# Three groups instead of four for the second fullest expert, and another place for the halves of the emptiest

**Profiler page.** How to read it: one execution, slowest core, us unless ns; L and a number is a source line. 1 busy time by engine, 2 the same in 40 slices (tenths; PEclk the granted TensorE clock), 3 DMA queues, 4 the chain that set the end, 5 groups by cost and what they waited for, 6 DMA issues and landing times.

```text
span 2251.6 us, 61130 instructions
## 1 busy us (share of the span) xinstructions
PE 2111.1 (94%) x28103; PEld 1425.1 (63%) x28103; DVE 588.8 (26%) x1343; ACT 339.5 (15%) x749; POOL 347.5 (15%) x345
## 2 busy tenths in 40 slices
PE   6998889889999999998789899999999999999997
PEld 3545468548874885465588666666766667676675
DVE  2144453335430441235554500100010100001002
ACT  3104442111000000212542200000000000000001
POOL 1923355000000000193372000000000000000000
PEclk9999999999999999999799999999999999999998
DMA  9222464441322222032000699999889899989994
GB/s 321 89 84 90 153 223 139 165 149 43 107 75 75 75 94 95 0 112 75 1 3 3 245 405 375 403 406 404 304 317 384 335 388 335 386 328 409 405 323 181
DMA packets 173579, 478.75 MB, mean 213 GB/s; under 512 B 11034, under 2 KB 36490, under 8 KB 173194
## 3 DMA queue, kind: packets, MB, share of 16 engines
q1 hardware_dynamic: 170064, 473.95, 56.6%
q10 hardware_dynamic: 3258, 0.86, 0.2%
HBM read 473.74 MB, written 1.05 MB: 211 GB/s over the span
## 4 chain that ended last, share of the span: by engine, by line
PE 74%; DVE 3%; issue 2%; ACT 2%; DMA 1%; DVEq 0%; SPq 0%; ACTq 0%
PE bank L654 72%; PE bank L657 2%; DMA ring<-in_moe_w_dram 1%; ACT ring L1477 1%; ACT hT L1477 0%; DVE small L2038 0%; DVE ring L2194 0%; DVE ring L2288 0%; DVE xT L2270 0%; DVE work L1894 0%; DVE bank L2034 0%; ACT L1477 0%; DVE small L2139 0%; DVE ring L2188 0%; DVE ring L2082 0%
## 5 line engine op out<-in xcount | busy, mean ns | idle before, releaser
L654 PE MATMUL bank<-ring,hT 128*32 128x256 f32 (+2 forms) x12032 | 615.2, 353 | 11.8 <-issue 9.6
L654 PEld LDWEIGHTS bank<-ring,hT 128*32 128x32 f32 (+1 forms) x12032 | 406.8, 112 | 210.9 <-issue 23.1
L654 PE MATMUL bank<-hT,ring 128*128 128x256 f32 (+1 forms) x1392 | 435.8, 471 | 9.9 <-issue 3.5
L654 PE MATMUL bank<-ring 64*64 64x64 f32 (+5 forms) x5376 | 353.6, 259 | 33.9 <-ACT ring L1477 18.8
L654 PEld LDWEIGHTS bank<-hT,ring 128*128 128x128 f32 x1392 | 266.3, 194 | 165.6 <-issue 133.7
L654 PEld LDWEIGHTS bank<-ring 64*64 64x64 f32 (+3 forms) x5376 | 295.9, 146 | 83.9 <-issue 54.1
L654 PE MATMUL bank<-ring,gates 128*32 128x256 f32 x5152 | 289.6, 382 | 4.9 <-issue 2.4
L654 PEld LDWEIGHTS bank<-ring,gates 128*32 128x32 f32 x5152 | 177.7, 111 | 107.6 <-issue 5.3
L1477 ACT ACTIVATE gates<-bank 128x512 f32<-128x512 f32 (+3 forms) x134 | 59.8, 495 | 987.0 <-PE bank L657 584.5
L2579 DVE TENSOR_TENSOR gates<-gates,bank 128x512 f32<-128x512 f32 (+3 forms) x50 | 27.6, 581 | 612.6 <-PE bank L654 612.6
L654 PE MATMUL bank<-work,ring 128*128 128x512 f32 x352 | 151.6, 593 | 1.3 <-issue 0.7
(11 more groups left out here) (218 smaller groups left out, 1216.4 us busy)
## 6 DMA issues: line engine op xcount, KB each, us to landing
ring<-in_moe_w_dram SPq DMA_DIRECT2D x336, 1024.0 KB, 8.3
ring<-in_ada_w_dram SPq DMA_DIRECT2D x24, 2048.0 KB, 8.9
ring<-in_ffn_w_dram SPq DMA_DIRECT2D x23, 1024.0 KB, 7.9
ring<-in_w_in_dram SPq DMA_DIRECT2D x10, 2048.0 KB, 8.4
ring<-in_ffn_w_dram SPq DMA_DIRECT2D x5, 2048.0 KB, 7.7
ring<-in_w_out_dram SPq DMA_DIRECT2D x4, 2048.0 KB, 8.9
ring<-in_w_in_dram SPq DMA_DIRECT2D x2, 1024.0 KB, 16.3
table<-const_table SPq DMA_DIRECT2D x1, 1890.0 KB, 12.8
```

What stands on the lines that cost most here:

```text
L654: return nc.tensor.matmul(o, w, x, start=start, stop=stop)
```

**Starting point.**

| what | us |
| --- | --- |
| median of 3 runs | 2259.38 (2253.9 to 2260.73) |
| span of the profiled execution | 2251.6 |
| TensorE matmul busy | 2111.1 (94%) |
| VectorE busy | 588.8 (26%) |
| ScalarE busy | 339.5 (15%) |
| first and last issue of an expert's weight piece | 1258.9 and 2214.0 |
| first product of the first expert item gated by VectorE | 1306.0 |
| output rows of the last item copied by VectorE | 2232.55 |

**Computes.**

```python
logits = (h @ router_w).astype(jnp.float32)
top_logit, top_idx = lax.top_k(logits, TOP_K)          # TOP_K = 2 of N_EXPERTS = 8
gate = jax.nn.softmax(top_logit, axis=-1)
...
def expert_block(args):
    tok, e = args
    xb = h[tok]                                        # D_MODEL = 1024
    hid = jax.nn.silu(xb @ w_gate[e]) * (xb @ w_up[e]) # EXPERT_FF = 3584
    return hid @ w_down[e]
...
y = y.reshape(n_rows, d) * row_gate[:, None].astype(h.dtype)
return jnp.zeros_like(h).at[row_token].add(y)
```

**Modification.**

`GROUPS[6]` goes from 4 to 3, and with it the room of that column from 128 to 96 tokens. In `PLAN`, the first half of column 7 goes from behind column 5 to behind column 2, and its second half from the end to the place before column 6, which is now last. The order of the others is kept.

```diff
-GROUPS = (3, 2, 4, 3, 3, 3, 4, 1)
+GROUPS = (3, 2, 4, 3, 3, 3, 3, 1)
 BY_COUNT = (5, 0, 2, 3, 4, 1, 6)
 SPILL = 4
 WHOLE = (0, 1, 2, 3)
-PLAN = ((0, WHOLE), (1, WHOLE), (2, WHOLE), (3, WHOLE), (4, WHOLE), (5, WHOLE), (7, (0, 1)), (6, WHOLE), (7, (2, 3)))
+PLAN = ((0, WHOLE), (1, WHOLE), (2, WHOLE), (7, (0, 1)), (3, WHOLE), (4, WHOLE), (5, WHOLE), (7, (2, 3)), (6, WHOLE))
```

**Estimate beforehand.** The prediction took TensorE to bound the expert part: 35 us of work saved, less 2 us for a longer end and 3 us of waits, gives -30 us, from 2259.4 to about 2230 us, range 2221 to 2241.

**After the run.** New time over old: 0.9888, so faster.

| | kernel before | kernel after |
| --- | --- | --- |
| median | 2259.52 us (2253.9 to 2260.73, 4 runs) | 2230.29 us (2225.71 to 2235.08, 4 runs) |
| ratio, as recorded (not that of the two medians) | | 0.9888, 95% interval 0.9866 to 0.9909 |
| span of the profiled execution | 2251.6 us | 2227.9 us (its time 2229.76 us) |
| TensorE matmul busy | 2111.1 us | 2075.6 us |
| expert part | 931.5 us | 905.1 us |

The expert part is counted in all traces from the first gated product of the first expert (VectorE, line 2579) to the end of the last addition of expert rows (line 2562): 1305.99 to 2237.47 us before, 1309.24 to 2214.31 us after. It became 26.4 us shorter; what is ahead of it has the same code in both.

What follows compares the result with a forecast made beforehand.

Steps and rivals of the forecast that it cites:

- 35 us of work: Second fullest expert: dropping one group saves 0.84 us in each of 42 pieces, 35 us of TensorE work.
- 2 us for a longer end: Kernel's end: the new last item has three groups, so its scatter and last copy take about 2 us more.
- 3 us of waits: Behind the one-group halves: each leaves the ring of 14 pieces nearly empty, adding 3 us at both together.
- TensorE bounds this part: Expert part: TensorE is the limit and transfers hardly show, with 3.6 us of waits for them.
- The way to the other side: Second fullest expert has over 96 tokens: a four-group spill item at the end, about 157 us; chance one in ten.

Runs made afterwards that it cites:

- the first series: Changed kernel (three groups for the second fullest expert, new order of items) against the kernel before: 2230.29 us against 2259.52 us, ratio 0.9888.
- the second: Changed kernel again, unaltered, beside three groups with the old order, against new runs of the kernel before: 2225.59 us against 2259.37 us, ratio 0.9857.

**Why the prediction was right, and where its terms were not.**

The main cause of the outcome is TensorE work that is no longer done: the second fullest expert runs three groups of 32 tokens through all its weights, not four. (The expert part is the stretch from the first gated product of the first expert to the last addition of expert rows; a piece is one of the 42 transfers of 1 MB that bring an expert's weights; a half is one of the two one-group items into which the emptiest expert is cut; the new order puts each half one or more experts earlier, so that the second fullest expert ends the kernel.) Freed of the transfer load (half the bytes of each weight piece left out in both kernels), the kernel took 2234.3 us before and 2198.6 us with the change; the expert part took 911.1 and 874.0 us, 37 us less. With the full transfers the expert part shrank from 931.5 to 905.1 us, 26.4 us, and the time by 29.2 us in the first series (2259.5 to 2230.3) and 33.8 us in the second (2259.4 to 2225.6). The prediction said 2230 us and faster, and both held. Its mechanism, less TensorE work, is right. That the number fits so closely is in part luck: of its sum, 35 us of work less 2 us for a longer end less 3 us of waits, the first and the last term err in opposite ways, and with the sizes measured below (38, 2 and 11 us) the sum is 25 us, against 26.4 us measured in the expert part; the other 3 us of the first series lie outside it.

- **"TensorE bounds this part."** Right. Three groups alone, with the old order, brought 23.4 us (2256.2 to 2232.8) and 24.8 us (2259.4 to 2234.6); the new order alone brought nothing but a loss (2256.2 to 2263.5, ratio 1.0023, interval 1.0008 to 1.0039).
- **The work of a group, 0.84 us a piece, 35 us in all.** Too small. It came from a four-group stretch of 151.0 us less a three-group stretch of 122.3 us, as if both were pure work. The three-group stretch held waits: with the transfers halved it took 120.0 us (1667.95 to 1787.97), while the four-group one stayed at 151.0 (1516.94 to 1667.95). The two stretches differ by one group in 34 pieces, because 8 of the 42 in each already belong to the next expert. So a group of a piece is 31.0 / 34 = 0.91 us and the group of a whole expert about 38 us.
- **A longer end, 2 us.** Right. From the copy of the last item's output to the last rows added went 4.9 us with one group and 7.3 us with three. Less this, 38 us of work becomes 36, where the two kernels with halved transfers differ by 37. The 1 us between them is open.
- **3 us of waits, because the half empties the ring.** This is the term that failed, in size and in kind. Between halved and full transfers the expert part grows by 20.41 us before the change and by 31.05 us after, so the load costs 10.6 us more than it did. The ring was emptied as forecast, but waits for weights rose by only 0.6 us (3.6 to 4.2). TensorE's idle time without a shown cause rose instead, from 12.1 to 21.5 us, all of it in or just behind the last chunk of an expert, where the products are short and use up instructions fastest. With half the weight bytes it fell to 2.0 us. Only part of the rise, from 3.4 to 9.1 us, lies in the two experts behind the first half, where the refill keeps the transfer engines at 406 and 384 GB/s (362 and 364 before). Another 3.9 us lie in the last expert, which has no such waits while it has four groups: dropping its group alone, in the old order, gave it 4.6 us. So the lost group itself brings waits that the forecast had nowhere. The forecast had read the wait rows of the kernel before and counted only the 3.6 us for weights, not the 12.1 us in the row above them.
- **The end of the old order.** The forecast did not ask what three groups would do without the move. There the last one-group half runs on a ring that the three-group expert before it leaves no slack to fill: 5.7 and 8.4 us of waits for weights in that half, in two profiles, and its last products at half the clock (0.50 granted). From its last gated product to the copy of its rows it took 17.7 and 18.1 us, where the kernel before took 7.5. In time the old order is 9.0 us slower (2234.6 against 2225.6). Order and group depend on each other: the move costs 5 to 7 us with four groups in the late expert and gains 9 with three.
- **The way to the other side, more than 96 tokens for that expert, the rest of which would run over all its weights once more, at about 2385 us.** It did not come: 336 pieces after the change as before it.
- **What is left.** The time fell by 3 to 7 us more than the expert part of the profiles. The expert part itself repeats well (905.1 and 905.0 us in two profiles of the changed kernel, 913.4 and 914.2 us in two with the old order). What scatters lies ahead of it: the first gated product came at 1303 to 1317 us in eight profiles, with one code up to there. The profile of before (span 2251.6 us) was one of its shorter executions. That this scatter makes up the 3 to 7 us is likely but not shown, and no run here explains it.

**What to carry to other kernels.**

When work is taken off an engine that streams weights through a ring, the transfers come nearer to being the limit, and the order of heavy and light items can decide whether that shows: here a light item at the end, behind an expert that had lost its slack, ran on an empty ring, and the same item before a heavier last one did not. Don't take the difference of two stretches for pure work before both are free of waits; half the transfer bytes, everything else alike, is a cheap way to see what the work alone takes. Read idle time under "issue" together with the GB/s of the same stretch: if it grows as the transfers saturate and breaks off in the middle of a tile, look at the instruction fetches as well as at the data.

**What the runs showed of the hardware.**

- Instructions come through the same 16 transfer engines as the data: the page of the changed kernel lists, next to the queue of the weights, one with 218 packets of 16 KB.

```profile
q1 hardware_dynamic: 170064, 473.95, 56.7%
q8 instruction: 218, 3.57, 0.7%
```

- In the last chunk of an expert with three groups, beside 399 GB/s of weights, a 16 KB fetch came every 6.1 us at best, and beside 188 GB/s every 3.3 us at best. The shortest gap beside 390 GB/s or more in the whole expert part of the changed kernel was 5.2 us. Products of 128 columns, 127 of them in 3.69 us, outrun such a rate.
- Gathering 32 columns cost as much as gathering 96: 32 products in 3.66 us (before, at 2009.21 us) against 3.71 us (at 1763.20 us). And behind the narrow one, with TensorE busy throughout, the granted clock dipped to a mean of 0.83 for 10 us, so that the same 96 products took 7.07 us, not 5.39. In eight profiles the products behind a gather of 32 columns were slowed so in 11 of 16 places, and behind the gathers of 64 columns or more in none. Why it fell in some and not in others is not shown. TensorE's timeline and the windows before, at those places:

```profile
2009.21 3.66 PE L654 MATMUL bank<-work 128*128 128x32 f32 x32
2012.80 7.07 PE L654 MATMUL bank<-ring,gates 128*32 128x256 f32 x96
```

```profile
1763.20 3.71 PE L654 MATMUL bank<-work 128*128 128x96 f32 x32
1766.84 5.39 PE L654 MATMUL bank<-ring,gates 128*32 128x256 f32 x96
```

```profile
2005.00:2010.00 5.00, 5.00 (x85) 4.55 (x75) 0.00 (x0) 0.49 (x1) 0.00 (x0) 1.00 1.01 382
2010.00:2015.00 5.00, 5.00 (x54) 3.95 (x57) 0.00 (x0) 0.55 (x2) 0.00 (x0) 0.83 0.78 305
2015.00:2020.00 5.00, 5.00 (x84) 2.87 (x80) 0.06 (x1) 0.00 (x0) 0.00 (x0) 0.83 0.28 64
```
